# Reordering VectorE's work, the row scatter and the last group of a two-layer decoder trunk with eight experts

## The diff under test

Seven moves: (1) in both mixers VectorE splits the transposed merge output ahead of one weight unit; (2) the logits are turned two tiles sooner in TensorE's program; (3) the normed rows and the weighing of the choices move from the opening of item 0 into its groups 1 to 3, and a weight split goes ahead of the two gathered splits; (4) GpSimd works out the rows' places and scatters ahead of the overflow tables, and also makes item 7's weighted selection, which VectorE made; (5) add_row works in halves of 512 columns, one in each of eight turns; (6) in the last group of item 7 and later items the activation is transposed within the previous down projection and the last weight unit is split in two halves; (7) the output leaves in three transfers where it left in four.

```diff
@@ -429,14 +430,12 @@
-            for t in range(TB):
-                for ch in range(2):
-                    a = slice(ch * COL, (ch + 1) * COL)
-                    if (t, ch) == (1, 0):
-                        continue
-                    sp.wait_ge(s_y[ch], t + 1)
-                    sp.dma_start(out[0, t * P:(t + 1) * P, a], h_tok[:, t, a]).then_inc(s_out, 16)
-            sp.wait_ge(s_out, 16 * 2 * TB)
+            sp.wait_ge(s_y[0], 1)
+            sp.wait_ge(s_y[1], 1)
+            sp.dma_start(out[0, 0:P, :], h_tok[:, 0, :]).then_inc(s_out, 16)
+            sp.wait_ge(s_y[1], 2)
+            sp.dma_start(out[0, P:2 * P, COL:D], h_tok[:, 1, COL:D]).then_inc(s_out, 16)
+            sp.wait_ge(s_out, 16 * 3)
@@ -475,22 +474,7 @@
-            pool.wait_ge(s_hnorm, TB)
-            pool.dma_start(gain, row(gain_final, D)).then_inc(s_gain, 16)
-
             pool.wait_ge(s_over, 1)
-            pool.tensor_scalar(r_meta[:, 0:1], r_cum[:, E - 1:E], float(E), None, ALU.add)
-            link(pool.tensor_scalar(r_slot, r_rank, -1.0 - P, None, ALU.add))
-            for j in range(OVER):
-                link(pool.tensor_scalar(r_hot, r_cum, float(j + 1), None, ALU.is_equal))
-                link(pool.tensor_tensor(r_hot, r_hot, r_over, ALU.mult))
-                for src, to in ((r_slot, item_slot), (r_w, item_w)):
-                    link(pool.tensor_tensor(r_t, src, over(r_hot, TB), ALU.mult))
-                    sum_experts(to[:, :, E + j:E + j + 1], r_t)
-                link(pool.tensor_tensor(r_hot, r_hot, c_expert, ALU.mult))
-                sum_experts(r_meta[:, 1 + j:2 + j], r_hot)
-            pool.tensor_copy(meta[:], r_meta[0:1, :]).then_inc(s_meta, 1)
-
             link(pool.tensor_tensor(r_shift, r_cum, c_expert, ALU.subtract))
             link(pool.tensor_scalar(r_shift, r_shift, float(N_EXP - 2), float(P), ALU.add, ALU.mult))
...
             link(pool.tensor_copy(row_to[:], r_to))
             link(pool.tensor_scalar(r_to, r_to, float(SENT * P - 1), None, ALU.min))
             link(pool.tensor_copy(row_from[:], r_to))
+            pool.wait_ge(s_hnorm, TB)
+            pool.dma_start(gain, row(gain_final, D)).then_inc(s_gain, 16)
             pool.wait_ge(s_blank, 16 * (ITEMS * P // ZERO_ROWS))
             for c in range(2):
                 for t in range(TB):
                     pool.indirect_dma_start(out=h_rows, out_offset=bass.IndirectOffsetOnAxis(ap=row_to[:, c, t:t + 1], axis=0),
                                             in_=h_tok[:, t, :], in_offset=None).then_inc(s_sent, 16)
+            pool.tensor_scalar(r_meta[:, 0:1], r_cum[:, E - 1:E], float(E), None, ALU.add)
+            link(pool.tensor_scalar(r_slot, r_rank, -1.0 - P, None, ALU.add))
+            for j in range(OVER):
+                link(pool.tensor_scalar(r_hot, r_cum, float(j + 1), None, ALU.is_equal))
+                link(pool.tensor_tensor(r_hot, r_hot, r_over, ALU.mult))
+                for src, to in ((r_slot, item_slot), (r_w, item_w)):
+                    link(pool.tensor_tensor(r_t, src, over(r_hot, TB), ALU.mult))
+                    sum_experts(to[:, :, E + j:E + j + 1], r_t)
+                link(pool.tensor_tensor(r_hot, r_hot, c_expert, ALU.mult))
+                sum_experts(r_meta[:, 1 + j:2 + j], r_hot)
+            pool.tensor_copy(meta[:], r_meta[0:1, :]).then_inc(s_meta, 1)
+            pool.wait_ge(s_ga, 2)
+            for t in range(TB):
+                slot, w = item_slot[:, t, SENT:SENT + 1], item_w[:, t, SENT:SENT + 1]
+                last = pool.tensor_scalar(pick_w[:, t, :], c_slot, slot, w, ALU.is_equal, ALU.mult)
+            last.then_inc(s_pickw, 1)
@@ -740,10 +742,15 @@
-            def down(u, par, tbs, acc, ready_a, ready, first, last_group, halves=None, between=None):
+            def down(u, par, tbs, acc, ready_a, ready, first, last_group, halves=None, between=None, half_ready=None):
                 pe.wait_ge(s_atl, ready_a)
-                pe.wait_ge(s_lo, ready)
+                if half_ready is not None:
+                    pe.wait_ge(s_lo_half, half_ready)
+                else:
+                    pe.wait_ge(s_lo, ready)
                 for ch in range(2):
+                    if half_ready is not None and ch:
+                        pe.wait_ge(s_lo, ready)
                     for t in range(tbs):
                         if between is not None:
                             between(ch, t)
@@ -895,7 +902,13 @@
-                down(MOE_U0 + TAIL + 2, 0, 1, acc1, ff0(i) + (g + 1), moe_unit(i, TAIL + 3), False, False)
+
+                def last_act(ch, t):
+                    if ch:
+                        act_transpose(1, 1, ff0(i + 1))
+
+                down(MOE_U0 + TAIL + 2, 0, 1, acc1, ff0(i) + (g + 1), moe_unit(i, TAIL + 3), False, False,
+                     between=None if sent else last_act)
 
@@ -909,8 +922,8 @@
-                act_transpose(1, 1, ff0(i + 1))
-                down(MOE_U0 + ITEM_UNITS - 1, 1, 1, acc1, ff0(i + 1), moe_unit(i, ITEM_UNITS), False, True, halves=s_half)
+                down(MOE_U0 + ITEM_UNITS - 1, 1, 1, acc1, ff0(i + 1), moe_unit(i, ITEM_UNITS), False, True, halves=s_half,
+                     half_ready=i - (SENT - 1))
-            square(MOE_U0 + 1, 1, [bank[0], bank[1]], lambda t, k: turn_logits() if (t, k) == (0, 3) else None)
                     merge(l, 0, t)
                 static(u + U_BR + 1 + SPLIT)
+                split_transposed(4 * l + 2, 0)
                 static(u + U_BR + 2 + SPLIT)
-                split_transposed(4 * l + 2, 0)
                 dve.wait_ge(s_used, u + U_OUT)
                 for t in range(TB):
                     merge(l, 1, t)
@@ -1491,12 +1504,14 @@
                 dve.tensor_tensor(aT_lo[:, par, 0:n], bank[2 * par if tbs > 1 else par][:, 0:n],
-            def turn(split_at, k, par, tbs, done, last=False, down_too=True, rows=None):
                 split_at(3)
                 times_up(par, tbs, done + 1)
+                if between is not None:
+                    between()
                 if rows is not None:
                     split_gathered(rows)
                 if not last:
@@ -1576,7 +1591,6 @@
-            normed_rows(0)
             dve.wait_ge(s_log, 1)
@@ -1667,39 +1681,74 @@
-                normed_rows(1)
                 times_up(0, TB, ff0(0) + 1)
+                static(MOE_U0 + SPLIT)
                 split_picked(0)
-                static(MOE_U0 + SPLIT)
                 split_picked(1)
-                weigh_choices()
                 static(MOE_U0 + SPLIT + 1)
 
-            def middle(i, sent=False, fetched=False):
-                turn(lambda j: split_at(i, 2 + j), 1, 1, 1, ff0(i) + 1)
+            def first_middle():
+
+                turn(lambda j: split_at(0, 2 + j), 1, 1, 1, ff0(0) + 1, between=weigh_choices)
+                turn(lambda j: split_at(0, 5 + j), 1, 0, 1, ff0(0) + 2, between=lambda: normed_rows(0))
+                turn(lambda j: split_at(0, 8 + j), 1, 1, 1, ff0(0) + 3, between=lambda: normed_rows(1))
+                with dve.Fori(1, EXPERT_G // 2 - 2) as pair:
+                    for q in range(2):
+                        v = 5 + 3 * q
+                        turn(lambda j: split_at(0, v + j, pair), 1, q, 1, pair * 2 + (ff0(0) + (2 + q)))
+                turn(lambda j: split_at(0, TAIL - 3 + j), 1, 0, 1, ff0(0) + (EXPERT_G - 2))
+                turn(lambda j: split_at(0, TAIL + j), 1, 1, 1, ff0(0) + (EXPERT_G - 1), rows=1)
+
+            def middle(i, sent=False, fetched=False, between=None):
+                turn(lambda j: split_at(i, 2 + j), 1, 1, 1, ff0(i) + 1, between=between)
                 if not sent:
                     dve.wait_ge(s_bkh, i + 1)
                     dve.tensor_scalar(back[:], bank[4][:, 0:T], 0.0, None, ALU.is_gt).then_inc(s_bkl, 1)
                 pairs = EXPERT_G // 2 - 2
-                starts = [0, pairs] if not fetched else [0] + list(range(pairs - 2 * TB + 1, pairs + 1))
-                for n, (a, b) in enumerate(zip(starts, starts[1:])):
-                    with dve.Fori(a, b) as pair:
-                        for q in range(2):
-                            v = 5 + 3 * q
-                            turn(lambda j: split_at(i, v + j, pair), 1, q, 1, pair * 2 + (ff0(i) + (2 + q)))
-                    if fetched:
-                        add_row(n // TB, n % TB)
+                unrolled = 2 * TB if fetched else 0
+                with dve.Fori(0, pairs - unrolled) as pair:
+                    for q in range(2):
+                        v = 5 + 3 * q
+                        turn(lambda j: split_at(i, v + j, pair), 1, q, 1, pair * 2 + (ff0(i) + (2 + q)))
+                for n in range(unrolled):
+                    for q in range(2):
+                        v = 5 + 3 * q + RAW * (pairs - unrolled + n)
+                        turn(lambda j: split_at(i, v + j), 1, q, 1, ff0(i) + (2 * (pairs - unrolled + n) + 2 + q),
```

(66 more changed lines are left out.)

## What the kernel has to compute

```python
for layer in range(DEPTH):
    h = rms_norm(x, norm_mix[layer])
    ...
    merged = gates[:, :, 0] * y_a + gates[:, :, 1] * y_b + gates[:, :, 2] * y_c
    x = x + jnp.einsum('btd,de->bte', merged, w_out[layer])
    h = rms_norm(x, norm_ffn[layer])
    if layer % 2 == 0:
        x = x + swiglu(h, w_gate[idx], w_up[idx], w_down[idx])
    else:
        x = x + moe_swiglu(h, w_router[idx], w_gate[idx], w_up[idx], w_down[idx])
return rms_norm(x, norm_final)

def moe_swiglu(h, w_router, w_gate, w_up, w_down):
    logits = jnp.einsum('btd,de->bte', h, w_router)
    top_val, top_idx = lax.top_k(logits, TOP_K)
    top_w = jax.nn.softmax(top_val, axis=-1)
    combine = jnp.sum(jax.nn.one_hot(top_idx, N_EXPERTS) * top_w[..., None], axis=-2)
    for e in range(N_EXPERTS):
        out = out + combine[..., e:e + 1] * swiglu(h, w_gate[e], w_up[e], w_down[e])
```

## Where the time went without the edit

| what | value |
|---|---|
| median of 3 runs | 1586.61 us |
| the profiled execution, its time and its span | 1586.36 us, 1584.4 us |
| busy over the span: PE, DVE, ACT, POOL | 1562.9, 1229.9, 1064.6, 89.5 us |
| PE busy in 840 to 960 us (items 1 and 2) | 119.91 of 120 us, DMA share 0.99, 377 GB/s |
| PE busy in 600 to 720, 720 to 840 us | 118.69, 117.40 us |
| PE busy in 1440 to 1560 us | 118.34 us |
| weight split on DVE, mean | 2292 ns, 427 times |
| full-width row sum on DVE, L1700, and normed row, L1576 | 1.28 us each |
| DVE from L1610 to L1619 (the choices) | 620.28 to 621.94 us |
| last instruction of PE starts | 1575.78 us |

### Its profile

One profiled execution on the slowest core, in us unless ns is written; L12 is line 12 of the kernel. 1 busy time (PEld: TensorE's weight loads), 2 busy tenths in 40 slices (PEclk: granted clock), 3 DMA queues, 4 the chain that ended last, 5 costly groups with the idle time before them and its releaser, 6 DMA issues.

```text
span 1584.4 us, 21042 instructions
## 1 busy us (share of the span) xinstructions
PE 1562.9 (99%) x7294; PEld 1289.2 (81%) x7294; DVE 1229.9 (78%) x1185; ACT 1064.6 (67%) x1124; POOL 89.5 (6%) x91
## 2 busy tenths in 40 slices
PE   9999999999999999999999999999999999999997
PEld 7888788888888877887888888888888888888875
DVE  6654864555665488988888888889889898898997
ACT  6566554444557646777777777777777777777775
POOL 0000000000000002960000000000000000000100
PEclk9999999999999999999999999999999999999999
DMA  9863445455553354999999999999999999999993
GB/s 362 297 199 127 160 186 190 183 187 183 186 184 133 123 191 172 364 355 417 388 382 378 374 379 385 371 382 379 380 379 374 380 375 383 382 376 371 418 375 128
DMA packets 75358, 472.80 MB, mean 298 GB/s; under 512 B 9216, under 2 KB 15104, under 8 KB 20656
## 3 DMA queue, kind: packets, MB, share of 16 engines
q1 hardware_dynamic: 72656, 462.80, 76.9%
q0 software_dynamic: 2512, 9.12, 1.4%
q10 hardware_dynamic: 144, 0.26, 0.0%
HBM read 459.57 MB, written 12.58 MB: 298 GB/s over the span
## 4 chain that ended last, share of the span: by engine, by line
PE 87%; POOL 5%; DVE 3%; ACT 2%; issue 2%; DMA 2%; SPq 0%; DVEq 0%; ACTq 0%; POOLq 0%
PE bank L529 27%; PE bank L531 27%; PE bank L530 27%; PE bank L739 2%; PE bank L610 1%; POOL gates L473 1%; PE bank L632 1%; ACT w_hi L971 1%; DVE w_lo L1315 1%; DMA h_rows<-work,row_to 1%; PE bank L620 1%; PE bank L564 1%; DMA raw_ring<-in_w_dense 1%; POOL gates L475 1%; POOL h_rows L512 0%
## 5 line engine op out<-in xcount | busy, mean ns | idle before, releaser
L1315 DVE TENSOR_TENSOR w_lo<-raw_ring,w_hi 128x2048 fp32r<-128x2048 f32 x427 | 977.6, 2292 | 208.9 <-ACT w_hi L971 196.0
L971 ACT CAST w_hi<-raw_ring 128x2048 fp32r<-128x2048 f32 x427 | 816.9, 1913 | 141.4 <-PE bank L531 133.7
L529 PE MATMUL bank<-w_hi,xg_hi 128*128 128x512 f32 x888 | 357.3, 402 | 2.7 <-DVE w_lo L1315 2.5
L531 PE MATMUL bank<-w_hi,xg_lo 128*128 128x512 f32 x888 | 347.6, 391 | 0.0
L530 PE MATMUL bank<-w_lo,xg_hi 128*128 128x512 f32 x888 | 345.6, 389 | 0.0
L529 PE MATMUL bank<-w_hi,t_hi 128*128 128x512 f32 x672 | 270.1, 402 | 4.5 <-DVE t_lo L1340 1.9
L530 PE MATMUL bank<-w_lo,t_hi 128*128 128x512 f32 x672 | 262.0, 390 | 0.0
L531 PE MATMUL bank<-w_hi,t_lo 128*128 128x512 f32 x672 | 262.0, 390 | 0.0
L529 PE MATMUL bank<-w_hi,aT_hi 128*128 128x512 f32 x536 | 210.8, 393 | 4.3 <-DVE aT_lo L1491 3.2
L530 PE MATMUL bank<-w_lo,aT_hi 128*128 128x512 f32 x536 | 208.7, 389 | 0.0
L531 PE MATMUL bank<-w_hi,aT_lo 128*128 128x512 f32 x536 | 208.7, 389 | 0.0
(11 more groups left out here) (196 smaller groups left out, 884.9 us busy)
## 6 DMA issues: line engine op xcount, KB each, us to landing
raw_ring<-in_w_moe SPq DMA_DIRECT2D x336, 1024.0 KB, 7.1
raw_ring<-in_w_dense SPq DMA_DIRECT2D x91, 1024.0 KB, 4.8
h_rows<-kT SPq DMA_DIRECT2D x22, 256.0 KB, 6.5
gates<-h_rows SPq DMA_DIRECT2D x7, 512.0 KB, 7.5
y_rows<-gates POOLq DMA_DIRECT2D x7, 512.0 KB, 8.6
raw_ring<-in_w_dense SPq DMA_DIRECT2D x8, 256.0 KB, 6.5
gates<-in_x_T SPq DMA_DIRECT2D x2, 512.0 KB, 5.5
xs<-in_x SPq DMA_DIRECT2D x2, 512.0 KB, 10.2
```

Source lines behind the costliest of these rows:

```text
L529: pe.matmul(to, l_hi, r_hi, start=first, stop=False)
L531: return pe.matmul(to, l_lo, r_hi, start=False, stop=last)
L971: act.copy(w_hi[:, u % SPLIT, :], raw_ring[:, u % RAW, :]).then_inc(s_hi, 1)
L1315: dve.tensor_tensor(w_lo[:, s, :], raw_ring[:, u % RAW, :], w_hi[:, s, :].bitcast(F32), ALU.subtract).then_inc(s_lo, 1)
```

## Forecast, written ahead of the run

TensorE was taken to bound the kernel, so each gap in it counts; 2.5 + 1.8 + 1.1 + 1.0 + 1.0 + 0.1 - 0.3 - 0.3 = 6.9 us saved gave 1579.7 us, range 1576.8 to 1584.5 us.

## On the chip

Change in run time: -0.67%.

The changed kernel took 1575.51 us (median of 4 runs, 1575.16 to 1576.05) against 1586.36 us (4 runs, 1584.97 to 1590.33) for the kernel before: 10.85 us less, ratio 0.9933, 95% interval 0.992 to 0.9945. Timed again on the chip of the last two experiments it took 1575.92 us against 1584.60 us: 8.7 us less, ratio 0.9945, interval 0.9928 to 0.9961. Forecast were 6.9 us and 1579.7 us.

What follows compares the result with a forecast made beforehand.

Steps and rivals of the forecast that it cites:

- The mixers' outputs: Two TensorE waits for t_lo, 1.9 us together; each split goes ahead of a weight split, so 1.8 us comes back.
- The late weights at item 0's end: Weight queue stood until the scattered rows landed, and TensorE waited 2.5 us; an earlier scatter saves 2.5 us.
- Item 0's opening: Wait for aT_lo behind the choices in item 0: 1.1 us saved, against two added charges of 0.3 us each.
- The charge of 0.3 us for the weight split: In item 0's opening, a weight split preceding the first gathered split holds TensorE some 0.3 us.
- The other charge: Normed rows (2 x 1.28 us) and choices (1.6 us) press VectorE in item 0's first groups: 0.3 us added.
- the last down projection: Wait for aT_lo ahead of it, 0.9 us; last transpose hidden under the previous down projection: counted as 1.0 us saved.
- the row sums: Waits for aT_lo behind item 7's full-width row sums of 1.28 us; halves fit VectorE's idle time: 1.0 us saved.
- The logits turned sooner: Moves VectorE's routing by 1.4 us, but TensorE reaches the ranks in its own order: 0 saved.
- The output in three transfers: At the output, one transfer fewer, but a larger one: 0.1 us saved.
- The feared loss: Scatter beside the weight stream holds up weights by its whole 10.8 us: 1590.5 us; chance of slower 0.04.

Runs made afterwards that it cites:

- the last two experiments: Changed kernel with VectorE's opening of item 0 alone put back, 1576.88 us; and the changed kernel itself timed again beside it, 1575.92 us.

## Looking back

### Why the prediction was wrong

The change removed eleven short gaps of TensorE, the engine that is busy almost without a pause, and that is the measured outcome: the gaps held 8.3 us of recorded idle in the profile before and were worth 11.3 us by the starts of the matmuls, less 0.5 us newly paid. The mechanism was forecast for each part, and the parts that were to close gaps closed them; the sum of 6.9 us was too small, against 10.9 us in the first comparison and 8.7 us in the second.

The step that failed: every gap was sized by the idle time that the trace puts in front of the matmul. Matmuls here are recorded as 0.39 us but start every 0.227 us, and the second one after a gap comes 0.11 us late on top, so a gap costs its recorded idle and about 0.27 us more. With thirty gaps added to the changed kernel, by one more 1.28 us VectorE operation per pair of groups in items 1 to 6, the recorded idle was 7.2 us, TensorE fell 16.1 us behind by starts, and the kernel took 1591.87 us against 1575.92 (timed on two chips). Over eleven gaps the surplus is 3 us, most of what the first comparison has over the forecast; two more of the eleven, 0.20 and 0.47 us of recorded idle, were not in the forecast at all. "Perfetto Trace Analysis" of the Trainium skill says (Tensor Engine Instruction) that the profiler estimates a matmul's end and does not observe it; the traces here agree, with ends 0.16 us behind the next start. "TensorE: Matmul & The Clock Gate" of the Trainium skill says (Step-by-step: what each phase is for) that the drain of one matmul overlaps the next in a stream; by that, the 0.16 us by which a recorded matmul outlasts the next start could be such a drain, which costs nothing in a stream; no run here separates the drain from the rest.

The other way went the stall at item 0's end. Its 2.51 us came from one execution with a large stall; with the scatter's new order alone the time fell by 0.8 us. Two errors of opposite sign thus stood in the sum, and that the repeated comparison, 8.7 us, lies only 1.8 us above 6.9 is in part luck.

Point by point:

- The mixers' outputs, forecast 1.8 us from two waits for t_lo. By starts 2.5 us; with this swap alone the kernel took 1582.78 us against 1584.87, 2.1 us less. Right in kind, short by the surplus of two gaps.
- The late weights at item 0's end, forecast 2.5 us. In the compared pair of traces 2.8 us, but with GpSimd's order changed alone the kernel was only 0.8 us faster (1584.08 us). Too large as a typical value: the stall had 2.51 us recorded in one profile and 0.61 and 0.47 us in two others with the same order of the scatter (2.8, 1.6 and 1.4 us by starts), and SyncE's queue had stood for the scatter for 11.2, 10.1 and 9.9 us. It was read from a single execution. Kernels with the old order of the scatter spread by 1.6 to 5.4 us from their fastest run to their slowest (five sets of 4 to 25 runs), those with the new one by 0.7 to 1.4 us (five sets of 4 to 10 runs), which fits a stall that varies and was removed; that the stall makes all of that spread was not shown. It is also the likely cause of much of the 2 us by which the two comparisons differ.
- Item 0's opening, forecast 1.1 us gained and 0.6 us paid. By starts 1.9 us gained, since a second wait there, 0.20 us for the gathered split, was not in the forecast, and 0.5 us paid. With the opening put back the kernel took 1576.88 us against 1575.92, 1.0 us more. The charge of 0.3 us for the weight split put ahead of the split of the gathered rows did not fall due: it ran from 611.64 to 613.92 us, while TensorE gathered, and the gathered rows' split began at 613.96 us, when its input was there. The other charge, for the normed rows and the choices in the first groups, was 0.5 us against 0.3, and shows as no gap: the matmul behind a transpose comes 0.31 us late at 626.65 us and 0.07 us late at 635.14 and 643.65 us, with no idle in brackets.
- Item 7, forecast 1.0 us for the last down projection and 1.0 us for the row sums. By starts 1.2 and 2.4 us, and 0.5 us at 1462.45 us, where a gap of 0.47 us, put down to no engine, stood in the trace before and was not counted (lines below). It was VectorE too: the weighted selection of 0.60 us at 1461.42 us put its aT_lo split off to 1461.94 us. With item 7's changes alone the kernel took 1581.22 us against 1584.87, 3.7 us less. This was the largest shortfall, because it had the most and the shortest gaps.
- The logits turned sooner: forecast 0, measured 0. The router's chain on VectorE ended at 607.29 us and not at 610.70, but TensorE reached the ranks (small matmuls of the router) at 608.76 us, 2.05 us sooner than before, all of it gained in the mixers.
- The output in three transfers: forecast 0.1 us, measured 0 (10.7 and 10.8 us from the first matmul of the combination to the end).
- The feared loss, a scatter beside the weight stream, did not come: with the scatter's new order alone the traffic between 640 and 700 us was 407 GB/s in place of 365, and TensorE started 272 matmuls in both.

The gap at the start of item 7 before the change, VectorE and then TensorE:

```profile
1461.42 0.60 DVE L1635 TENSOR_SCALAR gates<-val,gates 128x128 f32<-128x128 f32 x2
1461.94 0.41 DVE L1491 TENSOR_TENSOR aT_lo<-bank,aT_hi 128x256 fp32r<-128x256 f32 x1
1462.45 0.47 PE L529 MATMUL bank<-w_hi,aT_hi 128*128 128x512 f32 x1 [0.47 <-issue]
```

The last group of item 7 after the change, VectorE:

```profile
1557.78 0.42 DVE L1498 TENSOR_TENSOR gates<-gates,bank 128x256 f32<-128x256 f32 x1 [1.50 <-ACT gates L1150]
1558.12 1.22 DVE L1732 TENSOR_TENSOR w_lo<-raw_ring,w_hi 128x1024 fp32r<-128x1024 f32 x1
1559.36 0.42 DVE L1504 TENSOR_TENSOR aT_lo<-bank,aT_hi 128x256 fp32r<-128x256 f32 x1
1559.70 1.22 DVE L1732 TENSOR_TENSOR w_lo<-raw_ring,w_hi 128x1024 fp32r<-128x1024 f32 x1
```

The product of the activation is now ahead of the weight split (1557.78 us), the transposes run inside the previous down projection (1558.53 us), and aT_lo is done at 1559.78 us, before TensorE asks for it at 1560.14 us. That is the gap of 0.92 us before.

### What to carry to other kernels

Where TensorE is the engine that hardly pauses, count its gaps and price each by the starts of the matmuls around it, not by the idle in the brackets; thirty gaps of 0.24 us cost twice what they showed. Compare the number of matmuls started in a window rather than busy time, and lay the two traces over each other by starts: the lead then shows where each microsecond came from. A stall that hangs on when a transfer lands wants more than one profile before it is put into a sum.

### What the runs showed that was not expected

- A short gap's recorded idle is only about half of its cost: 0.24 us recorded, 0.51 us by starts, thirty times over; some 16 us in the time against 7.2 us recorded.
- The stall behind the same blocked queue was 2.51, 0.61 and 0.47 us in three profiles, with the queue blocked for 11.2, 10.1 and 9.9 us.
- A scatter of 2 MB by rows ran beside the weight stream at 407 GB/s in all and delayed no matmul; the stream alone ran at about 377 GB/s between 840 and 960 us, where TensorE was busy 119.91 of 120 us.
